# Retention states kept as running sums on VectorE, and attention matmuls issued in pairs over both halves of the TensorE array

## The diff under test

It does four things.

- `weigh_values` writes one copy: `one_w`, the sum of the two masked weights, times the values. `state(c)` multiplies 128 columns a head into bank 0 alone, and no longer accumulates.
- A new `add_state(c)` on DVE adds the bank to a forward and a backward sum, each times the mask `side`. The forward sum of chunks 1 to 6 lives in the upper half of `sig_r` (c = 1) or `sig_a`, the last one goes to `state_f`; the backward sum stays in `state_b`. TensorE waits for `state_added` before it overwrites bank 0 and before `y`. ACT's copy to `states` is gone, and two sigmoids wait until the place they write to is free.
- `scores(g)` takes two query heads of both key/value heads, in turn from the lower and the upper 64 partitions; `values` does likewise with 64-column halves, and has twelve matmuls of 256 columns where there were six of 512.
- DVE and ACT orders: `normalise(1)` goes ahead of `tile_low(11)`, `weigh_values(7)` ahead of `tile_low(19)`, and `tile_high(8)` behind `exps(0)`.

```diff
...
             def state(c):
...
                 pe.wait_ge(v_far_done, c)
+                need(pe, state_added, 2 * (c - 1))
                 for h in range(RH):
-                    at_col = 2 * P * (h % 2)
-                    mm = pe.matmul(ps[:, h // 2, at_col:at_col + 2 * P], k_tok[:, P * h:P * h + P], flat(v_far[:, h, :, :]),
-                                   start=c == 1 and h % 2 == 0, stop=c == CH - 1, skip_group_check=True)
+                    mm = pe.matmul(ps[:, 0, P * h:P * h + P], k_tok[:, P * h:P * h + P], v_far[:, h, :], start=True, stop=True)
                 mm.then_inc(group_done, 1)
 
-            def scores(kv):
-                begin(f"scores{kv}")
-                rows = slice(64 * kv, 64 * kv + 64)
-                for a in range(GRP):
-                    mm = pe.matmul(ps[:, 2 + a, 0:3 * P], qa_t[rows, a, :], ka_t[rows, :], start=True, stop=True)
+            def scores(g):
+                begin(f"scores{g}")
+                for a in range(2):
+                    for kv in range(2):
+                        rows = slice(64 * kv, 64 * kv + 64)
+                        mm = pe.matmul(ps[:, 2 + 2 * kv + a, 0:3 * P], qa_t[rows, 2 * g + a, :], ka_t[rows, :], start=True,
+                                       stop=True)
                 mm.then_inc(group_done, 1)
...
             begin("values")
             pe.wait_ge(p_copied, 6)
-            for kv in range(2):
-                mine = slice(64 * kv, 64 * kv + 64)
+            for g in range(2):
                 for j in range(3):
-                    mm = pe.matmul(ps[mine, 5, :], va[:, j, mine], probs_t[kv][:, j, :], start=j == 0, stop=j == 2)
+                    for kv in range(2):
+                        mine, pair = slice(64 * kv, 64 * kv + 64), slice(2 * P * kv, 2 * P * kv + 2 * P)
+                        mm = pe.matmul(ps[mine, 5, 2 * P * g:2 * P * g + 2 * P], va[:, j, mine], probs_t[g][:, j, pair],
+                                       start=j == 0, stop=j == 2)
...
             begin("y")
-            pe.wait_ge(copied, copy_of("states"))
+            pe.wait_ge(state_added, 2 * (CH - 1))
...
-            act.wait_ge(group_done, ended(f"state{CH - 1}"))
-            act.activation(states[:, :, :, :].rearrange("p h d n -> p (h d n)"), slot(0), ACT.Copy).then_inc(copied, 1)
             root_ahead()
...
                 dve.wait_ge(group_done, ended(f"v{c}"))
-                for d in range(2):
-                    v = dve.tensor_tensor(v_far[:, :, d, :], heads(ps[:, bank_of(f"v{c}"), :]),
-                                          v_w[:, c, d, :].unsqueeze(2).to_broadcast([P, RH, P]), ALU.mult)
-                v.then_inc(v_far_done, 1)
+                dve.tensor_tensor(v_far[:, :, :], heads(ps[:, bank_of(f"v{c}"), :]),
+                                  one_w[:, c, :].unsqueeze(2).to_broadcast([P, RH, P]), ALU.mult).then_inc(v_far_done, 1)
+
+            def add_state(c):
+
+                dve.wait_ge(group_done, ended(f"state{c}"))
+                need(dve, state_added, 2 * (c - 1))
+                total = heads(ps[:, 0, :])
+                kept_f = heads(state_f[:, :]) if c == CH - 1 else (sig_r if c == 1 else sig_a)[:, 4:8, :]
+                was_f = (sig_r if c == 2 else sig_a)[:, 4:8, :]
+                kept_b = heads(state_b[:, :])
+                for d, (to, was) in enumerate(((kept_f, was_f), (kept_b, kept_b))):
+                    if c == 1:
+                        dve.tensor_scalar(to, total, side[:, c, d:d + 1], None, ALU.mult).then_inc(state_added, 1)
+                    else:
+                        dve.scalar_tensor_tensor(out=to, in0=total, scalar=side[:, c, d:d + 1], in1=was, op0=ALU.mult,
+                                                 op1=ALU.add).then_inc(state_added, 1)
...
```

More of the change, by code:

```diff
@@ L299, in block_program @@
         term_b = at("term_b", [P, HALF], F32, offset=AT_X + 8 * KB)
-        v_far = at("v_far", [P, RH, 2, P], F32, offset=AT_X + 10 * KB)
+        v_far = at("v_far", [P, RH, P], F32, offset=AT_X + 10 * KB)
+        state_b = at("state_b", [P, HALF], F32, offset=AT_X + 12 * KB)
         ka_tok = at("ka_tok", [P, 3 * P], F32, offset=AT_X + 10 * KB)
@@ L318, in block_program @@
         y_sq = at("y_sq", [P, HALF], F32, offset=AT_X + 6 * KB)
-        states = at("states", [P, RH, 2, P], F32, offset=AT_X + 10 * KB)
+        state_f = at("state_f", [P, HALF], F32, offset=AT_X + 10 * KB)
         q_tok = at("q_tok", [P, HALF], F32, offset=AT_X + 18 * KB)
@@ L339, in block_program @@
         v_w = small("v_w", [P, CH, 2, RH])
+        one_w = small("one_w", [P, CH, RH])
         own_w = small("own_w", [P, 1])
@@ L483, in halves @@
             return a.rearrange("p (g f d) -> p g f d", g=g, f=2)
-        COPIES = ["ka", "qa", "k", "q", "states", "y", "m0", "m1"]
+        COPIES = ["ka", "qa", "k", "q", "y", "m0", "m1"]
         SPLIT = ["att", "x0", "x1"] + [f"h{g}" for g in range(FG + 1)]
@@ L1174, in _ @@
                 pe.matmul(ps[:, 2, cols_h], ret_p[:, h, :], v_own[:, cols_h], start=True, stop=False)
-                pe.matmul(ps[:, 2, cols_h], q_f[:, cols_h], states[:, h, 0, :], start=False, stop=False)
-                mm = pe.matmul(ps[:, 2, cols_h], q_b[:, cols_h], states[:, h, 1, :], start=False, stop=True)
+                pe.matmul(ps[:, 2, cols_h], q_f[:, cols_h], state_f[:, cols_h], start=False, stop=False)
+                mm = pe.matmul(ps[:, 2, cols_h], q_b[:, cols_h], state_b[:, cols_h], start=False, stop=True)
             mm.then_inc(group_done, 1)
@@ L1683, in _ @@
             tile_high(7)
-            tile_high(8)
             def exps(kv):
@@ L1701, in sigmoid @@
                 to = (sig_r, sig_a)[i // 2][:, 4 * (i % 2):4 * (i % 2) + 4, :]
+                if i % 2 == 1:
+                    act.wait_ge(state_added, 2 * (2 if i == 1 else CH - 1))
                 act.activation(to, heads(ps[:, bank_of(f"gate{i}"), :]), ACT.Sigmoid, scale=rinv_own).then_inc(sig_done, 1)
             exps(0)
+            tile_high(8)
             copy_probs(0)
@@ L2231, in _ @@
                               ).then_inc(v_w_done, 1)
+            dve.wait_ge(v_w_done, 1)
+            dve.tensor_tensor(one_w[:, :, :], v_w[:, :, 0, :], v_w[:, :, 1, :], ALU.add).then_inc(v_w_done, 1)
             def maxima(kv):
@@ L2239, in maxima @@
                 dve.wait_ge(max_step, 4 * kv + 2)
-                own = sink[:, GRP * kv:GRP * kv + GRP]
-                dve.scalar_tensor_tensor(out=top[:, :], in0=mx[:, :], scalar=HD_SCALE, in1=own, op0=ALU.mult, op1=ALU.max
-                                         ).then_inc(max_step, 1)
+                own = sink.rearrange("p (k a) -> p k a", k=2)[:, :, 2 * kv:2 * kv + 2]
+                dve.scalar_tensor_tensor(out=two(top[:, :]), in0=two(mx[:, :]), scalar=HD_SCALE, in1=own, op0=ALU.mult,
+                                         op1=ALU.max).then_inc(max_step, 1)
                 dve.wait_ge(max_step, 4 * kv + 3)
-                dve.tensor_tensor(snk[:, :], own, top[:, :], ALU.subtract).then_inc(max_step, 1)
+                dve.tensor_tensor(two(snk[:, :]), own, two(top[:, :]), ALU.subtract).then_inc(max_step, 1)
                 dve.tensor_scalar(negm[:, :], top[:, :], -1.0, None, ALU.mult).then_inc(bias_done, 1)
@@ L2273, in _ @@
             weigh_values(2)
+            add_state(1)
             tile_low(9)
@@ L2277, in _ @@
             weigh_values(3)
+            add_state(2)
             maxima(1)
+            normalise(1)
             tile_low(11)
             rotate_keys(4, "state3")
-            normalise(1)
+            add_state(3)
             tile_low(12)
@@ L2285, in _ @@
             rotate_keys(5, "state4")
+            add_state(4)
             tile_low(14)
@@ L2294, in _ @@
             rotate_keys(6, "state5")
+            add_state(5)
             own_decays()
@@ L2308, in _ @@
             rotate_keys(7, "state6")
+            add_state(6)
             tile_low(17)
             tile_low(18)
+            weigh_values(7)
             tile_low(19)
-            weigh_values(7)
+            add_state(7)
             tile_low(20)
```

9 lines of the change are left out of this document (5 added, 4 removed).

## What the kernel has to compute

```python
# retention, one direction; the other runs on the reversed sequence
kv = jnp.einsum('bhnkd,bhnke->nbhde', kc * k_dec[None, :, None, :, None], vc)
g_c = jnp.exp(c * lg).astype(kv.dtype)[:, None, None]
def step(state, kv_n):
    return g_c * state + kv_n, state
_, states = lax.scan(step, jnp.zeros_like(kv[0]), kv)
cross = jnp.einsum('bhncd,nbhde->bhnce', qc * q_dec[None, :, None, :, None], states)
# window attention: 8 query heads in 2 groups of 4, one key/value head each
sc = jnp.einsum('bnqhgd,bnkhd->bnhgqk', qb, kb).astype(jnp.float32) * (ATT_HD ** -0.5)
m = jnp.maximum(jnp.max(sc, axis=-1, keepdims=True), snk)
p = jnp.exp(sc - m)
p = p / (jnp.sum(p, axis=-1, keepdims=True) + jnp.exp(snk - m))
o = jnp.einsum('bnhgqk,bnkhd->bnqhgd', p.astype(vb.dtype), vb)
```

## Baseline

| | |
|---|---|
| runs | 967.98 us median of three (966.47, 967.98, 1016.64) |
| the profiled execution | 965.03 us; its slowest core, 7, spans 963.2 us |
| other cores in it | 952.9 to 959.4 us, granted clock 0.989 to 0.995 |
| PE busy in the span | 928.9 us (96%) |
| DVE / ACT / POOL busy | 655.0 / 446.1 / 335.7 us |
| HBM | 126.76 MB read, 20.71 MB written |

### Profiler output for the unedited kernel

The page is one execution under the profiler, slowest core; times in us unless marked ns, Lnnn a source line. Parts: engine busy times, 40 slices in busy tenths (PEclk is TensorE's granted clock), DMA queues, the critical chain, the costliest instruction groups (busy, mean ns, idle before and its releaser), DMA issues.

```text
span 963.2 us, 10814 instructions; the slowest of 8 cores (952.9 to 963.2 us)
## 1 busy us (share of the span) xinstructions
PE 928.9 (96%) x4113; PEld 752.4 (78%) x4113; DVE 655.0 (68%) x741; ACT 446.1 (46%) x532; POOL 335.7 (35%) x242
## 2 busy tenths in 40 slices
PE   4799999999999999999999999998999999999997
PEld 3488888888888888887877888887778878858886
DVE  4988866657566666667866667667675537449976
ACT  6553343333333333336446655446533334449674
POOL 3222544444425434366768778870000000000000
PEclk9999999999999999999999999999999999999999
DMA  7025324323423233439762554304513255999992
GB/s 243 23 53 177 101 86 143 99 88 100 128 80 120 75 133 99 153 103 310 264 197 67 195 188 135 104 13 163 220 66 131 61 177 186 326 290 314 334 331 78
DMA packets 73379, 148.17 MB, mean 154 GB/s; under 512 B 5232, under 2 KB 37104, under 8 KB 68464
## 3 DMA queue, kind: packets, MB, share of 16 engines
q1 hardware_dynamic: 61008, 135.07, 43.0%
q10 hardware_dynamic: 12320, 12.42, 4.3%
HBM read 126.76 MB, written 20.71 MB: 153 GB/s over the span
## 4 chain that ended last, share of the span: by engine, by line
PE 82%; DMA 6%; DVE 5%; POOL 3%; ACT 2%; issue 2%; SPq 0%; ACTq 0%; DVEq 0%
PE ps L820 53%; PE ps L978 23%; PE ps L987 2%; POOL lo L2523 2%; DMA b_lo<-wout 2%; DMA x<-xT 1%; PE ps L1053 1%; DVE x L1881 1%; DVE a_lo L1863 1%; PE ps L1004 1%; DMA b_spill<-diff 1%; DMA t_lo<-b_spill 1%; ACT hi L1443 1%; DMA wt_raw<-w 1%; PE ps L1061 1%
## 5 line engine op out<-in xcount | busy, mean ns | idle before, releaser
L2001 DVE SCALAR_TENSOR_TENSOR x<-ps,x 128x512 f32<-128x512 f32 x140 | 94.5, 688 | 56.8 <-PE ps L820 55.6
L978 PE MATMUL ps<-wt_part,a_hi 128*128 128x512 f32 (+1 forms) x392 | 119.7, 386 | 2.0 <-ACT x_tok L1659 1.3
L2462 POOL TENSOR_TENSOR gb<-gb,rstd 128x512 f32<-128x512 f32 x21 | 45.8, 2182 | 161.1 <-DVE gb L1921 138.8
L978 PEld LDWEIGHTS ps<-wt_part,a_hi 128*128 128x128 f32 x392 | 72.2, 190 | 17.0 <-DVE wt_part L1844 1.4
L1844 DVE TENSOR_TENSOR wt_part<-wt_raw,wt_part 128x2048 fp32r<-128x2048 f32 (+1 forms) x33 | 73.8, 2254 | 15.2 <-ACT wt_part L1349 15.1
L978 PE MATMUL ps<-wt_part,a_lo 128*128 128x512 f32 (+1 forms) x200 | 76.1, 380 | 0.0
L820 PE MATMUL ps<-t_hi,hi 128*128 128x512 f32 x176 | 69.7, 396 | 3.5 <-DVE x L2001 3.1
L1349 ACT ACTIVATE wt_part<-wt_raw 128x2048 fp32r<-128x2048 f32 (+1 forms) x33 | 61.4, 1891 | 16.9 <-DMA wt_raw<-w 13.0
L820 PE MATMUL ps<-t_lo,hi 128*128 128x512 f32 x176 | 69.1, 393 | 0.0
L820 PE MATMUL ps<-t_hi,lo 128*128 128x512 f32 x176 | 69.0, 392 | 0.0
L820 PE MATMUL ps<-t_hi,hi_a 128*128 128x512 f32 x168 | 66.5, 396 | 1.4 <-ACT diff L1406 1.4
(11 more groups left out here) (369 smaller groups left out, 2261.4 us busy)
## 6 DMA issues: line engine op xcount, KB each, us to landing
wt_raw<-w SPq DMA_DIRECT2D x38, 1024.0 KB, 9.3
st_a<-win SPq DMA_DIRECT2D x21, 512.0 KB, 3.6
st_b<-win SPq DMA_DIRECT2D x21, 512.0 KB, 5.0
b_spill<-diff SPq DMA_DIRECT2D x41, 256.0 KB, 4.9
t_lo<-b_spill SPq DMA_DIRECT2D x20, 512.0 KB, 9.1
low_plain<-w SPq DMA_DIRECT2D x10, 1024.0 KB, 7.1
high_plain<-w SPq DMA_DIRECT2D x9, 1024.0 KB, 15.9
b_spill<-rawv SPq DMA_DIRECT2D x33, 256.0 KB, 5.0
```

Source lines behind the costliest of these rows:

```text
L978: mm = pe.matmul(to if units[b] < SOLID_UNITS else two(to), left[a], columns(units[b], start, n)[rows], start=first and part == 0, stop=la ...
L2001: dve.scalar_tensor_tensor(out=x[:, m, part], in0=ps[:, bank, :], scalar=0.5, in1=x[:, m, part], op0=ALU.mult, op1=ALU.add).then_inc(xacc, 1)
L2462: pool.tensor_tensor(gb[:, R], gb[:, R], rstd[:, R], ALU.mult).then_inc(g2_scaled, 1)
```

## On the chip

The edit saved 1.1% of the run time.

| | before | after |
|---|---|---|
| runs, median | 967.23 us of four (965.89 to 1016.64) | 956.12 us of four (953.43 to 957.00) |
| ratio | | 0.9892, 95% interval 0.9863 to 0.9920 |
| the profiled execution | 965.03 us, span 963.2 (core 7) | 956.9 us, span 955.1 (core 6) |
| its cores | 952.9 to 963.2 us | 944.8 to 955.1 us, granted clock 0.990 to 0.994 |

By the interval the gain is 7.7 to 13.3 us of 967.2, by the ratio 10.4; the forecast was 8.8 us and 958.4.

The account below looks back on a forecast made before the run. From 676.5 to 957.3 us the chain of waits runs through PE alone. Terms 5.9 + 2.4 + 0.8 - 0.3 = 8.8 us give 956.2 against the profiled execution, 958.4 typically; range 955.5 to 964.0.

Parts of the forecast that it names:

- Term 1: State groups on PE: each falls from 1.73 to 0.89 us, the seven save 5.9 us.
- Term 2: Score groups on PE: row halves overlap, saving 1.2 us each of 2.77, 2.4 us for both.
- the rival of the row halves: Scores: row halves don't overlap, nothing saved there, 960.8 us; chance 14% together with column halves going one after the other.
- Term 3: Attention values on PE: two alternated chains of 256-column passes take 2.8 us instead of 3.63, saving 0.8 us.
- the rival of a strict order: Attention values: under strict program order the old order would have taken 5.2 us and the change would give 2.4.
- Term 4: Projection behind `state(7)`: PE waits for ACT to empty the bank of `g`, charged at 0.3 us.
- DVE's additions at nothing: Addition pairs of 1.3 us, net 4.6 us more DVE work, cost nothing on the path; cushion 1.3 us before `y`.
- DVE late: From `state(5)` to `y`: additions of some 4 us instead of 0.69 make it slower than before, 968 or more; chance 3%.
- Moved steps at nothing: Reordered normalising, weighting and tile steps on DVE and ACT cost nothing, as PE's projections hide them.
- The stream: Second SwiGLU block: weight loads wait for PE to free buffers, so the stream was expected to shift with PE.
- a stream that doesn't move: Second SwiGLU block: PE gains only the 2.2 us the tiles are ahead of it, 965.0 us; chance 9%.
- sign of error: Second SwiGLU block: waits for `tile_low` behind 870 us would show the forecast wrong.

Follow-up runs that it names:

- experiment 1: Changed kernel with scores, maxima and attention values as in the kernel before: first scores to `y` 115.72 to 115.76 us on all cores.
- experiment 2: Kernel before with only the paired scores, attention values and their maxima: first scores to `y` 117.82 to 117.98 us on five cores, 118.14 to 118.72 on three.
- experiment 3: Changed kernel with the halves inside a group not alternated, lower then upper: scores 1.50 us, attention values 3.22, first scores to `y` 112.64.
- Experiment 10: Changed kernel with `gate3` in PSUM bank 1 and no wait for the silu of `g`: median 961.10 us, ratio 0.9906 to the kernel before.
- experiment 6: Changed kernel with chunk 3's values made by one of three part products, 16 matmuls fewer: 953.8 us, first scores to `y` 108.54 to 108.58.

## Afterwards

### Why the prediction was right, and where it was not

- **What bounds the kernel: right.** Every microsecond of pitch taken out between first scores and `y` came out of that piece, on eight cores alike. Apart, the two halves of the change add up to it: 5.65 on every core in experiment 1, and 3.4 to 3.6 in experiment 2 on the five cores where PE did not wait for the probabilities.
- **Term 1, states, 5.9: right.** 0.89 a group, 7 x 0.84 = 5.9. A form that stands in the same trace carries over to 0.01 us.
- **Term 2, scores, 2.4: right, 0.2 small.** 1.49 instead of 2.77, 2 x 1.28 = 2.56. Row halves overlap almost fully: 1.4 was the bound for two chains side by side. With that the rival of the row halves falls, and experiment 3 shows that two heads of each half need not alternate. The Trainium skill's "TensorEngine Tiling (Array Packing)", "Key Properties", would have given 1.4, and the trace agrees with it to 0.1.
- **Term 3, attention values, 0.8: right in size (0.89), and the reason was half of it.** I spoke of chains of 256 columns alternated from the start. The size did nothing (2.73 against 2.74); the order did all. I also sized the rival of a strict order too high. The Trainium skill's "TensorE: Matmul & The Clock Gate", "The mechanism", says that matmuls start and end in program order, and shows those of different tiles overlapping. So only neighbours of different halves could run side by side: an estimate of 11 x 0.43 = 4.7 us for the old attention values, not 5.2, and for the blocks of experiment 3 of 7 x 0.35 = 2.45 in the scores and 21 x 0.216 = 4.5 in the values. The runs have 3.63, 1.50 and 3.22, so the trace disagrees with that order between two halves of the array all the same.
- **Term 4, the wait, -0.3: right in place, 0.17 in size.** Experiment 10 takes it away and gets 0.16.
- **DVE's additions at nothing: right on the path.** A pair is 1.33 us (1.3 forecast), its cushion before `y` 1.5 at the projection's end (1.3); DVE's busy time grew by 6.1 us, where 4.6 was forecast, which cost nothing. But the replay had covered one stretch only, and at another, tile 12, the lateness of two chunks adds up. So the rival "DVE late" needed less than I had priced: additions of in effect 2.1 us each ((2.89 + 1.33) / 2) lost 8.1 to 9.7 us (1.6 of the 9.7 by the clock), where I had put that loss at additions of 4 us.
- **Moved steps at nothing: right, and they are needed.** Without them the middle piece is up to 1.2 us longer, by core.
- **The stream: this step missed a part.** "I expect it to shift with PE" holds for its start, and for 12.8 us on most cores (experiment 6). It does not hold for its end. The block was bound by its stream but for the small margin that I read in the earlier trace rows, 2.2 us, and I kept that only as the price of a stream that doesn't move. Moved in part, it cost 0 to 1.1 us in two traces, and more in those of other chips. The forecast's sign of error, "waits for `tile_low` appeared behind 870 us", did appear: 0.4 us on `h_lo`, right behind DVE's `low_cols`.
- **The sum.** 5.88 + 2.56 + 0.89 - 0.17 = 9.16, measured 9.23 in the middle piece; less 0 to 1.1 at the end, 8.1 to 9.2 against 8.8 forecast. The measured 10.4 has an interval that holds them. In the two traced pairs the gain was 8.1 and 10.2, and what lay between was mostly the untouched first block; no trace shows more than 9.2 as the work of the edits, so the rest of the 10.4 is chance as far as the traces go. The typical run before was 967.2, as taken.

### What to carry to other kernels

Where TensorE bounds a stretch, count its passes times their columns, look for groups that leave rows or columns of the array idle, and issue the two halves in turns or in blocks of at most four passes; halving the matmuls is not needed for it. Work can be handed to an idle-looking engine for nothing only as far as its tightest place allows, and that place must be sought along the whole stretch. Lateness of several rounds adds up where the engine's idle time is itself a wait for its own late results. Ahead of a block that is bound by its loads a gain lasts if the loads wait for buffers which the faster engine frees; inside the block the same work saved was worth nothing on the slowest cores.

### What had not been expected of the hardware

- Two halves of the array overlap across blocks of four passes (rows, 1.50 against 1.49 us) and partly across blocks of six (columns, 3.22 against 2.74, and 3.63 with passes of 512); the second chain starts beside the third pass of the first.
- After the same PE wait of 2.6 us the granted clock was 0.50 for 3.4 us on four cores (0.72 over 6 us) and 1.00 on the other four, 1.6 us of difference for the same program.
- The last piece, bound by its weights, took 125.5 to 126.7 us in the changed kernel's two traces, and on another chip, with only `gate3` in another bank, 126.2 to 130.5 (1.6 of the 130.5 by a granted clock of 0.50 on that core).
